# A hybrid attention and convolution decoder layer on eight cores: four conv buffers with interleaved taps, running sums in PSUM, and shifted loads and fill work

### Which function is being tuned?

```python
proj = x @ w_in                                   # q | k | v | u ; 4 x 2048 x 10240
# group B: per head two causal softmax maps, q and k with partial rotary
o = (softmax(q1 k1^T) - lam * softmax(q2 k2^T)) @ v
attn_out = rms_norm(o, subln_g) * (1 - lambda_init)       # 2048 wide
# group A: GLU, causal depthwise conv with 31 taps, LayerNorm, silu
c = a * sigmoid(gate)                                     # 2048 channels
c = silu(layer_norm(depthwise_conv_31(c) + conv_b))
mix = concat([attn_out, c]) @ w_o
h = layer_norm(alpha * x + mix)
y = layer_norm(alpha * h + (silu(h @ w_gate) * (h @ w_up)) @ w_down)
```

### Which lines change?

There are four conv input and sum buffers instead of two, and the taps of two neighbouring blocks take turns on VectorE. ScalarE does the first tap of each block; the plan's clock charges a tap 0.16 us extra when no other block is there, and nothing when there is one. On even cores TensorE's projection jobs use banks 6 and 7 too for the first `lead` jobs of the LN stage. On odd cores 24 quanta go ahead of the first scores instead of none, and V of head 7 and K of the second half change places; on even cores 48 quanta instead of 16 are kept for after the attention. The weight loads behind the attention wait for the loads of the mixed activations of the first half, and those of the second half follow one another. LayerNorm 1 has four residual buffers, and the first five weight slots of the second half are loaded without waiting for its end. In the tail the running sum of squares and the reciprocal deviation that VectorE reads lie in PSUM.

```diff
+        self.lead = 0
         self.order()
+        if not kind:
+            self.lead = sum(len(done) for done in self.ln_done[0])
+            self.order()
+            assert self.lead == sum(len(done) for done in self.ln_done[0])
...
         self.CCW = 32 + T
-        self.CC = [m.new(f"cc{i}", [128, self.CCW], F32) for i in range(2)]
-        self.A2 = [m.new(f"a2{i}", [128, T], F32) for i in range(2)]
+        self.CC = [m.new(f"cc{i}", [128, self.CCW], F32) for i in range(NCC)]
+        self.A2 = [m.new(f"a2{i}", [128, T], F32) for i in range(NCC)]
...
-        self.RES = [m.new(f"res{i}", [128, G], F32) for i in range(2)]
+        self.RES = [m.new(f"res{i}", [128, G], F32) for i in range(4)]
...
-        while self.taps and (self.td < self.tp or (j.kind == "a" and self.taps[0][0] <= j.g - 2)):
+        while self.taps and (self.td < self.tp or (j.kind == "a" and self.taps[0][0] <= j.g - NCC)):
             self.tap()
         if j.kind not in ("a", "r2"):
             return
         self.td = max(self.td, self.tp) + (dvt(j.n) if j.kind == "a" else 6 * dvt(j.n))
         self.dve.append(("job", j))
         if j.kind == "a" and j.c0 == self.gchunks[-1][0]:
-            self.taps += [(j.g, t) for t in range(31)]
+            self.taps += [(j.g, t) for t in range(1, 31)]
 
     def tap(self):
-        g, t = self.taps.pop(0)
-        self.td += dvt(self.T) + 0.06
+
+        other = [i for i, (g, t) in enumerate(self.taps) if g == self.taps[0][0] + 1][:1]
+        g, t = self.taps.pop(other[0] if other and self.turn else 0)
+        self.turn = not self.turn
+        self.td += dvt(self.T) + (0.0 if other else 0.16)
         self.dve.append(("tap", (g, t)))
         if t == 30:
             self.conv_end[g] = self.td
...
-            other = [("q", 0), ("q", 1), ("k", 0), ("k", 1)] + [("v", h) for h in range(7)]
+            other = [("q", 0), ("q", 1), ("k", 0), ("k", 1, 0), ("k", 1, 1)] + [("v", h) for h in range(8)]
...
-                end = self.conv_end.get(g - 2, max(self.td, self.tp) + left * (dvt(T) + 0.06))
+                end = 0.0 if g < NCC else self.conv_end.get(g - NCC, max(self.td, self.tp) + left * dvt(T))
                 if end <= self.tp + 12.0:
...
-        ringp.ids = [0, 1, 5, 6, 7] if kind else [0, 1]
-        for j in rest:
-            pass
+        ringp.ids = [0, 1, 5, 6, 7] if kind else [0, 1, 6, 7] if self.lead else [0, 1]
+        for i, j in enumerate(rest):
+            if not kind and i + 1 == self.lead:
+                ringp.ids = [0, 1]
...
-            list(self.vjobs(7, own_v, ringp, km=1))
+            for part in (2, 3):
+                for j in self.qkjobs("k", W_K, 1, own_k, 1, 1.0, ringp, part):
+                    j.km = 1
...
+        self.lead_jobs = [j for j in (self.of_bank(b, self.n_front + self.lead) for b in (6, 7)) if j] if self.lead else []
...
+        self.must0 = must[0] + (24 if kind else 4)
         cost = [0.0]
         for j in quanta:
             cost.append(cost[-1] + mmt(j.n, 4))
-        total = len(quanta) - 16
+        total = len(quanta) - (16 if kind else 48)
         weight = [0.5 + a.qk[0].chunks[a.qk[1]][1] / 512.0 if a.qk else 0.8 for a in self.slots]
...
+                for i, (q, w) in enumerate((("g", W_GT), ("u", W_UP))):
+                    if gi and 2 * fb + i == WOS:
+                        self.pool.append(("ln_end", None))
+                        ring = Ring([5, 6, 7] + [ring.next() for _ in range(WOS)])
                     take((q, gi, fb), pairs)
                     self.c_slot((q, gi, fb), w + fb, ring, (q, gi, fb))
                     if (q, gi, fb) == ("g", 0, 0):
                         pin |= take(("s1", 1), pairs) | take(("q1", 1), pairs)
-            if gi == 0:
-                self.pool.append(("ln_end", None))
-                ring = Ring(range(8))
-                pin.clear()
+            pin.clear()
...
+        pin |= take(("fs", 0), ones) | take(("rs", 0), ones)
...
 def dve_tap(v, k, S, g, t):
-    x, T = g % 2, k.T
+    x, T = g % NCC, k.T
     w = k.CST[:, C_CONVW + g * 31 + t:C_CONVW + g * 31 + t + 1]
-    if t == 0:
-        v.wait_ge(*S.glu.at(max(j.i for j in k.J if j.kind == "a" and j.g == g)))
-        if g >= 2:
-            v.wait_ge(*S.tap.at((g - 2, 30)))
-        v.tensor_scalar(k.A2[x][:, :], k.CC[x][:, 2:2 + T], w, k.CST[:, C_CONVB + g:C_CONVB + g + 1], ALU.mult, ALU.add).then_inc(*S.tap.inc((g, t)))
-        return
-    v.wait_ge(*S.tap.at((g, t - 1)))
+    if t == 1:
+        v.wait_ge(*S.tap0.at(g))
+    else:
+        v.wait_ge(*S.tap.at((g, t - 1)))
     if t == 30 and g >= 2:
-        v.wait_ge(*S.cvs_st[x].at(g - 2))
-    v.scalar_tensor_tensor(out=(k.CVS if t == 30 else k.A2)[x][:, :], in0=k.CC[x][:, 2 + t:2 + t + T], scalar=w, in1=k.A2[x][:, :],
+        v.wait_ge(*S.cvs_st[g % 2].at(g - 2))
+    v.scalar_tensor_tensor(out=(k.CVS[g % 2] if t == 30 else k.A2[x])[:, :], in0=k.CC[x][:, 2 + t:2 + t + T], scalar=w, in1=k.A2[x][:, :],
                            op0=ALU.mult, op1=ALU.add).then_inc(*S.tap.inc((g, t)))
+
+
+def act_tap0(a, k, S, g):
+
+    x = g % NCC
+    a.wait_ge(*S.glu.at(max(j.i for j in k.J if j.kind == "a" and j.g == g)))
+    if g >= NCC:
+        a.wait_ge(*S.tap.at((g - NCC, 30)))
+    a.activation(out=k.A2[x][:, :], in_=k.CC[x][:, 2:2 + k.T], func=AF.Identity, scale=k.CST[:, C_CONVW + g * 31:C_CONVW + g * 31 + 1],
+                 bias=k.CST[:, C_CONVB + g:C_CONVB + g + 1]).then_inc(*S.tap0.inc(g))
...
         elif what == "att_end":
-            p.wait_ge(*S.mst_st[0].at(6))
-            p.wait_ge(*S.mst_st[1].at(7))
+            for q in range(4, 8):
+                p.wait_ge(*S.mh_ld[q].at((0, 0)))
         elif what == "ln_end":
-            for x in range(2):
-                p.wait_ge(*S.res_st[x].at((1, 30 + x)))
+            for x in range(4):
+                p.wait_ge(*S.res_st[x].at((1, 28 + x)))
...
+                for j in k.lead_jobs:
+                    pe.wait_ge(*S.evac(j))
...
         p = mpos(c)
+        if gi:
+            sp.wait_ge(*S.mh_ld[p // 4].at((0, half)))
         sp.dma_start(out=k.MH[gi][:, p:p + 4, :], in_=k.env["mts"][c:c + 4, :, gi * k.G:(gi + 1) * k.G].rearrange("c p t -> p c t")).then_inc(
-            *(S.mh2_ld if gi else S.mh_ld)[p // 4].inc((gi, half), 16))
+            *S.mh_ld[p // 4].inc((gi, half), 16))
...
 def dve_last_sq(v, k, S, f, dc):
+
     n = k.FIN[f]
+    run = k.bank(("fs", 0), n)
     v.wait_ge(*S.fsqc.at((f, dc)))
     if dc > 1:
         v.wait_ge(*S.fsq.at((f, dc - 1)))
-    elif f:
+    if dc == 31 and f:
         v.wait_ge(*S.c_mm.at(("q2", f - 1)))
-    first = k.FSQC[0][:, 0:n] if dc == 1 else k.FSQ[:, 0:n]
-    v.tensor_tensor(out=k.FSQ[:, 0:n], in0=first, in1=k.FSQC[dc % 3][:, 0:n], op=ALU.add).then_inc(*S.fsq.inc((f, dc)))
+    v.tensor_tensor(out=k.FSQ[:, 0:n] if dc == 31 else run, in0=run, in1=k.FSQC[dc % 3][:, 0:n], op=ALU.add).then_inc(*S.fsq.inc((f, dc)))
 
 
 def dve_rstd(v, k, S, f):
     n = k.FIN[f]
     v.wait_ge(*S.lnv_a.at((2, f, "rt")))
+    if f == 0:
+        for prev in k.U_prev["rs", 0]:
+            v.wait_ge(*S.unit(prev))
     v.reciprocal(out=k.RSTD[:, 0:n], in_=k.RSTD[:, 0:n]).then_inc(*S.lnv_v.inc((2, f, "rec")))
     v.wait_ge(*S.lnv_v.at((2, f, "rec")))
+    v.tensor_copy(out=k.bank(("rs", 0), n), in_=k.RSTD[:, 0:n]).then_inc(*S.lnv_v.inc((2, f, "copy")))
+    v.wait_ge(*S.lnv_v.at((2, f, "copy")))
 
 
 def dve_scale(v, k, S, f, dc):
     n, acc = k.FIN[f], k.FACC[f][:, dc, :]
-    v.tensor_tensor(out=acc, in0=acc, in1=k.RSTD[:, 0:n], op=ALU.mult).then_inc(*S.nmul.inc((2, f, dc)))
+    v.tensor_tensor(out=acc, in0=acc, in1=k.bank(("rs", 0), n), op=ALU.mult).then_inc(*S.nmul.inc((2, f, dc)))
...
-        if dc in (5, 15, 25):
-            dve_gu(v, k, S, 0, 0, dc // 10)
+        if dc in (2, 9, 18):
+            dve_gu(v, k, S, 0, 0, dc // 9)
...
-    x = dc % 2
+    x = dc % 4
     a.wait_ge(*S.nmul.at((1, gi, dc)))
     a.activation(out=k.MH[gi][:, dc, :], in_=k.ACC[:, dc, :], func=AF.Identity, scale=k.CST[:, C_LN1G + dc:C_LN1G + dc + 1],
                  bias=k.CST[:, C_LN1B + dc:C_LN1B + dc + 1]).then_inc(*S.mh_act.inc((gi, dc)))
-    if gi or dc >= 2:
-        a.wait_ge(*S.res_st[x].at((gi, dc - 2) if dc >= 2 else (0, 30 + dc)))
+    if gi or dc >= 4:
+        a.wait_ge(*S.res_st[x].at((gi, dc - 4) if dc >= 4 else (0, 28 + dc)))
...
+    if f == 0 and dc == 0:
+        for prev in k.U_prev["fs", 0]:
+            a.wait_ge(*S.unit(prev))
+    out = k.FSQC[dc % 3][:, 0:k.FIN[f]] if dc else k.bank(("fs", 0), k.FIN[f])
+    a.activation(out=out, in_=k.FACC[f][:, dc, :], func=AF.Square).then_inc(*S.fsqc.inc((f, dc)))
...
+    act_gu(a, k, S, 0, 0)
     act_var1(a, k, S, 1)
     for dc in range(32):
-        if dc in (1, 10, 20, 29):
-            act_gu(a, k, S, 0, dc // 9)
+        if dc in (4, 14, 23):
+            act_gu(a, k, S, 0, (dc + 5) // 9)
...
+    for q in range(4, 8):
+        sp.wait_ge(*S.mh_ld[q].at((0, 0)))
...
```

(48 more changed lines are left out.)

### What does the profiler show before the change?

One profiled execution on the slowest core, in us unless ns is written; L12 is line 12 of the kernel. 1 busy time (PEld: TensorE's weight loads), 2 busy tenths in 40 slices (PEclk: granted clock), 3 DMA queues, 4 the chain that ended last, 5 costly groups with the idle time before them and its releaser, 6 DMA issues.

```text
span 6027.2 us, 112646 instructions; the slowest of 8 cores (6002.3 to 6027.2 us)
## 1 busy us (share of the span) xinstructions
PE 5723.1 (95%) x46764; PEld 4552.8 (76%) x46764; DVE 1945.7 (32%) x2666; ACT 801.9 (13%) x1902; POOL 668.4 (11%) x1119
## 2 busy tenths in 40 slices
PE   6999978999889989999999999999999999999985
PEld 4665655677678778888888888888888888888862
DVE  4999964446544500001100011100011000032049
ACT  0000023346413410000000000000000000000015
POOL 1000000000211110001000001000011000011036
PEclk9999988999999999999999999999999999999997
DMA  9343344354899884448844448744468643389534
GB/s 166 68 96 72 80 95 98 79 102 101 181 177 207 195 157 71 73 77 191 185 78 78 79 95 193 174 78 78 73 139 200 128 71 71 53 194 205 101 85 158
DMA packets 318256, 723.48 MB, mean 120 GB/s; under 512 B 34736, under 2 KB 105392, under 8 KB 317744
## 3 DMA queue, kind: packets, MB, share of 16 engines
q0 software_dynamic: 141696, 456.19, 45.1%
q1 hardware_dynamic: 155824, 248.84, 12.5%
q10 hardware_dynamic: 20224, 11.15, 0.7%
HBM read 1029.57 MB, written 133.69 MB: 193 GB/s over the span
## 4 chain that ended last, share of the span: by engine, by line
PE 79%; DVE 11%; issue 4%; DMA 4%; ACT 1%; another core or an unknown queue 0%; DVEq 0%; POOL 0%; ACTq 0%; SPq 0%; POOLq 0%
PE ps L1655 41%; PE ps L1728 19%; PE ps L1018 9%; DVE ap1a L1143 9%; PE ps L1642 6%; PE ps L1741 1%; DMA asl<-wst 1%; DMA ammh<-mts 1%; DMA axt<-xto 1%; PE ps L1377 1%; PE ps L1418 1%; DMA mts<-alms 1%; DMA hres<-awres 1%; DVE aefsq L1821 0%; PE ps L1403 0%
## 5 line engine op out<-in xcount | busy, mean ns | idle before, releaser
L1655 PE MATMUL ps<-ammh,asl 128*128 128x272 bf16 x22016 | 2558.3, 279 | 31.5 <-DMA asl<-wst 20.6
L1655 PEld LDWEIGHTS ps<-ammh,asl 128*128 128x128 bf16 x22016 | 2157.0, 98 | 432.0 <-issue 32.3
L1728 PE MATMUL ps<-ahhid,asl 128*128 128x272 bf16 x9984 | 1157.1, 279 | 0.0
L1728 PEld LDWEIGHTS ps<-ahhid,asl 128*128 128x128 bf16 x9984 | 976.9, 98 | 179.6
L1018 PE MATMUL ps<-axt,asl 128*128 128x363 bf16 (+1 forms) x6144 | 989.5, 322 | 84.1 <-DMA axt<-xto 46.5
L1172 POOL DMA_DIRECT2D asl<-wst x936 | 496.0, 537 | 5082.0 <-PE ps L1655 2269.3
L1018 PEld LDWEIGHTS ps<-axt,asl 128*128 128x128 bf16 x6144 | 603.4, 99 | 439.7 <-issue 109.2
L1883 DVE TENSOR_TENSOR ahhid<-aesqg,ps 128x544 bf16<-128x544 f32 x168 | 121.2, 721 | 2334.8 <-PE ps L1655 2334.8
L1143 DVE SCALAR_TENSOR_TENSOR ap1a<-ap1cc,acst,ap1a 128x1088 f32<-128x1088 f32 x464 | 626.6, 1350 | 43.3
L1999 ACT ACTIVATE aesqg<-ps 128x544 f32<-128x544 f32 x168 | 104.7, 623 | 3543.3 <-PE ps L1655 3543.3
L1930 DVE TENSOR_TENSOR ahpin<-ahpin,ps 128x544 f32<-128x544 f32 x256 | 184.8, 722 | 927.2 <-PE ps L1728 842.2
(11 more groups left out here) (144 smaller groups left out, 2089.3 us busy)
## 6 DMA issues: line engine op xcount, KB each, us to landing
asl<-wst POOLq DMA_DIRECT2D x680, 512.0 KB, 8.1
ahpin<-hres SPq DMA_DIRECT2D x256, 272.0 KB, 7.0
hres<-ahpin SPq DMA_DIRECT2D x256, 272.0 KB, 5.5
asl<-wst POOLq DMA_DIRECT2D x128, 320.0 KB, 6.5
asl<-wst POOLq DMA_DIRECT2D x128, 304.0 KB, 6.8
hres<-awres SPq DMA_DIRECT2D x64, 272.0 KB, 7.3
axt<-xto POOLq DMA_DIRECT2D x16, 544.0 KB, 44.2
ap2xresp<-xto POOLq DMA_DIRECT2D x32, 272.0 KB, 4.3
```

Source lines behind the costliest of these rows:

```text
L1655: m = pe.matmul(k.unit(key, c), lhsT=k.SL[s][:, kc * 128:(kc + 1) * 128], rhs=k.MH[gi][:, kc, c * k.CW:(c + 1) * k.CW], start=(kc == 0), s ...
L1728: m = pe.matmul(k.unit(key, c), lhsT=k.SL[s][:, fi * 128:(fi + 1) * 128], rhs=k.HID[:, fi, t0:t0 + k.CW], start=(fi == 0), stop=(fi == len ...
```

### What were the times without the change?

| stretch | core 6: TensorE idle, us | core 1: TensorE idle, us |
|---|---|---|
| start (0 to 100) | 46.5 | 47.6 |
| conv front and LN stage (core 6: 100 to 1000; core 1: 100 to 950) | 68.0 | 63.5 |
| end of attention (core 6: 1600 to 1700; core 1: 2150 to 2200) | 34.6 | 19.1 |
| LayerNorm 1 (core 6: 2050 to 2150) | 31.5 | - |
| tail (core 6: 5780 to 6027; core 1: 5800 to 6003) | 98.0 | 85.4 |
| whole span | 304 | 369 |

### Did it help?

Faster: a run takes 1.8% less time than it did.

The changed kernel takes 5921.46 us, against 6029.66 us for the kernel before on the same chips: 108 us less. The ratio is 0.9818 with a 95% interval of 0.9806 to 0.9829; it is worked out from undisturbed executions alone, as are the times and spans further down, since some executions ran at a lower granted clock on one or both dies. The forecast was 5942 us, from 5895 to 5990. In the profiled execution the cores end between 5898.0 us (core 6) and 5922.3 us (core 1). Before, the even cores ended last by some 20 us; now even and odd cores end within 25 us of each other in no fixed order.

A forecast was written before the change was run, and what follows sets the result against it. TensorE was taken to bound the kernel, busy 5723 of 6027 us, leaving 304 us idle on core 6. Gains of 30, 15, 18 and 40 us sum to 103, cut to about 85: 5942 us, 80% between 5895 and 5990.

The forecast's parts named there:

- The tail: Last matmuls: sum and reciprocal in PSUM end the long addition and most of TensorE's 25.7 us wait; minus 40 us.
- the long addition: Tail: one VectorE addition of two SBUF operands, standing 32.4 us while GpSimd worked, should vanish with PSUM operands.
- The last step: Tail: once the long addition vanishes and 41 scalings save some 0.6 us each, GpSimd's own subtractions limit; so minus 40.
- It can only give back idle time.: Whole kernel: TensorE's matmul work stays as it is, so only idle time can return, 304 us on core 6.
- The conv front: Front stage: VectorE's taps set the order; turns and ScalarE's first tap return about 30 of 68 us TensorE idle time.
- The end of the attention: Even cores: 32 more quanta, about 15 us, fill TensorE's 33 us wait for the mixed activations; minus 15 us.
- LayerNorm 1: TensorE's 20.6 us wait for a weight load should mostly go, since five slots load earlier; minus 18 us.
- The discount: Whole kernel: terms overlap and part turns into new waits, so of the 103 us sum about 85 us is kept.
- The odd cores: Start some 20 us shorter, with similar terms: LN stage, 24.6 us first-scores wait, 33.3 us weight wait and tail.

### Why was the prediction right, and where its terms were off?

**The cause of the gain.** The forecast was 5942 us, 5921.46 us were measured, inside the range of 5895 to 5990 and with the direction right. The main cause is the tail: about 60 of 108 us. With only the running sum and the reciprocal put back into SBUF the changed kernel took 5975 to 5985 us; with only these two moved to PSUM the kernel before took 5963 to 5968 us. In the kernel before, VectorE and GpSimd worked at the same time on operands in SBUF, and the first addition of two SBUF operands stood for 33.3 us on core 2 while GpSimd ran its subtractions in a row. Without those subtractions, and with everything still in SBUF, that addition took 0.45 us and the tail was 49 us shorter.

The Trainium skill, page "SBUF — State Buffer", section "SBUF: two separate sides", calls a pair of SBUF ports an exclusive lock: of a GpSimd instruction and a VectorE instruction with two SBUF inputs, the one that starts first has it for the whole instruction, and the other is blocked. The experiment without subtractions agrees that the two are in each other's way. By that rule one would expect VectorE to wait for one GpSimd instruction, here about 0.8 us; the trace shows one wait over 35 whole ones in a row, and the measurement decides.

**The tail, forecast minus 40, measured minus 63 (even core 2) and minus 54 (odd core 3).** The forecast let the long addition vanish, let 41 scalings save some 0.6 us each, and took GpSimd's subtractions as the next limit. The first two came as forecast. The last step failed: after the change TensorE's last 768 matmuls wait for no other engine on core 2, only 2.6 us for a weight load, so that the subtractions did not limit them. They grew shorter too: those of 352 columns went from 1243 to 959 ns on core 2 (GpSimd's groups in the tail, before and after):

```profile
L1940 POOL TENSOR_TENSOR aefacc<-aefacc,aemeanb 128x352 f32<-128x352 f32 x32 | 39.1, 1243 | 0.0
```

```profile
L1977 POOL TENSOR_TENSOR aefacc<-aefacc,aemeanb 128x352 f32<-128x352 f32 x32 | 29.4, 959 | 1.8 <-DMA aefacc<-hres 1.8
```

VectorE's additions of the sum also lost their slowness (788 to 627 ns at 448 columns), as did 20 more scalings of 352 columns (772 to 512 ns); both were left out of the forecast. TensorE's idle time in the tail fell from 96.7 to 41.4 us on core 2.

**"It can only give back idle time."** The forecast started from this, and it missed a part. On core 2 some 7 of the tail's 63 us are matmul time: TensorE is busy there for 124.0 us instead of 131.4 us, and the mean granted clock of the tail rose from 0.81 to 0.87. Over the whole span the same matmuls took 20 us less on core 6, with the mean granted clock at 0.988 instead of 0.978. The mean granted clock was 1.00 from 2150 to 5740 us, where core 2 had no idle time, and 0.81 in the old tail, where TensorE stood idle for 97 of 228 us; so here closing a wait gave back a little more than the wait.

**The conv front, forecast minus 30, measured minus 25.** The forecast had VectorE's taps set the order of the front, with the gaps closed by taps in turn and the first tap moved to ScalarE. Right in size: with the front put back (two buffers, one block after another, the first tap on VectorE) the changed kernel took 5941.5 to 5948.7 us, 20 to 27 us more. But that both help was too simple. The gaps fell from 43.3 to 18.5 us and 33 us of overlap came on top, so that the taps were done 70 us earlier, and still nothing reached the end of the slowest core without ScalarE's first tap: with only that put back the kernel took 5944 to 5946 us. On the four odd cores turns alone did bring the output projection some 22 us forward. Part of the time turned into waits of the LN stage, 34.7 us for ScalarE's squares on core 2 with the first tap back on VectorE, against 21.7 us in the changed kernel and 12.2 us before.

**The end of the attention, forecast minus 15, measured minus 13 on core 2 and nothing on the odd cores.** The forecast was that 32 more quanta (pieces of four matmuls) kept back on the even cores fill the wait for the mixed activations. With the conv front as before, core 2 began the attention half of the output projection 13 us earlier than before the change, and the wait fell from 33.1 to 8.2 us on core 6 and from 34.3 to 17.4 us on core 2 in the changed kernel. The two more banks of the LN stage and the weight loads that start later are part of this; that the quanta alone did it is not shown.

**LayerNorm 1, forecast minus 18, measured minus 8 on core 2 and minus 1.5 on core 3.** This step failed. It took the 20.6 us wait of TensorE for a weight load as time to win. The load is early now, and TensorE waits 19.5 us at the same matmuls for the normalised activations, whose last pieces ScalarE writes. Two things make up the difference on core 2. Before, the last normalised activation was written 82.2 us after the first gate matmul and the matmuls went on after 96.7 us, so that the early load could win 14.5 us at most. After the change the last one is written only after 88.3 us: 6 us more, which took the gain down to 8 us. ScalarE waits there for stores of the residual, 18.6 us instead of 14.8 us, in spite of four buffers; why that chain grew stays open. From the first gate matmul to the first down matmul core 2 took 632.8 us before and 625.2 us after.

**The discount, from 103 to 85 us.** The forecast took 18 us off its sum for terms that overlap or turn into new waits. That did happen ahead of the tail: there 63 us were forecast and 46 us came on core 2 (38 us up to the output projection, 8 us around LayerNorm 1). The tail, which has nothing behind it that could take its gain away, gave 63 us instead of 40 us. The two errors almost cancel, 109 us against a sum of 103 us, and that the total came so close is in part luck.

**The odd cores.** They were forecast to start 20 us shorter with terms of like size. In the profiled execution they end at 5909 to 5922 us, and the even ones at 5898 to 5919 us: the odd ones gained 81 to 100 us, the even ones 108 to 129 us, and an odd core ended last in four of nine executions. So a further gain on one kind alone would hardly show.

### What carries over to other kernels?

Where GpSimd and VectorE work side by side, count VectorE's instructions with two SBUF operands as shared time: look for one that stands far longer than its twins, lay GpSimd's timeline beside it, and move one operand into a free PSUM bank. Price a tail by itself, since nothing behind it eats its gain, and price everything ahead of it by what stands behind the wait that the profile names. When a wait is removed, ask for the chain that came second: a load that comes early is worth at most its lead over that chain (14.5 of 18.5 us here), and less if the chain grows.

### What did the runs show of the hardware?

One VectorE addition of 288 columns with both operands in SBUF stood for 33.3 us beside a row of GpSimd subtractions on core 2, and took 0.45 us without them. 35 whole subtractions passed in that time (one of 288 columns takes 0.79 us, the later ones have 448 columns), and the addition ended 0.3 us after the last of them; on odd cores, with 256 columns, it stood for 24 us. In the second piece of the tail such additions took 788 ns on average for 448 columns instead of 634 ns. That average hides two values: on core 2 the 8 additions that ran while GpSimd stood idle took 619 ns, the 22 beside a GpSimd instruction 848 ns. So there the two engines let each other in, also in a row of 18 subtractions without a gap (core 6, GpSimd's and VectorE's timeline):

```profile
5909.82 21.41 POOL L1940 TENSOR_TENSOR aefacc<-aefacc,aemeanb 128x352 f32<-128x352 f32 x18
...
5921.40 0.82 DVE L1821 TENSOR_TENSOR aefsq<-aefsq,aefsqc 128x448 f32<-128x448 f32 x1
5922.14 1.19 DVE L1833 TENSOR_TENSOR aefacc<-aefacc,aerstd 128x288 f32<-128x288 f32 x1
```

Why they don't in the first piece stays open; a row without a gap alone does not decide it.

When the scalings no longer read two SBUF operands, the additions that still did slowed from 797 to 1078 ns on average at 448 columns: a part of the cost moved to them.

Two conv sums in turn let VectorE's instructions overlap: 464 taps of 1088 columns, of 1351 ns each, took 593 us of busy time instead of 627 us.
